# Convolution kernels of a state-space layer: four groups at four column positions of the array

### What does this kernel compute?

```python
y_fwd = _ssm_direction(ug, a_re[0], a_im[0], log_step[0], b_re[0], b_im[0], c_re[0], c_im[0])
y_bwd = jnp.flip(_ssm_direction(jnp.flip(ug, axis=1), a_re[1], ...), axis=1)
y = (y_fwd + y_bwd).reshape(bsz, s, SSM_WIDTH) + d.astype(f32) * uf
```

### Which lines change?

The tile positions of the four groups' outputs change: group j of a batch writes PSUM rows 32j to 32j + 15 (column position j of the array), and all four groups share one block of columns. The matmuls are issued with the real or imaginary part outermost and the group inside it. Copies, skip addition and store then cover all 128 partitions, half of whose rows are unused; the scratch in DRAM has 32 rows per group, and the skip table is laid out alike.

```diff
+TAP_ROWS = P // QG
-        kk = ub[0:SC, 0:QG * TAPS * SC].rearrange("p (g n) -> p g n", g=QG)
+        kk = ub[:, 0:TAPS * SC]
-        sk = [v[0:SC, 4 * QG * SC:5 * QG * SC].rearrange("p (g c) -> p g c", g=QG) for v in small]
+        sk = [v[:, 4 * QG * SC:4 * QG * SC + SC] for v in small]
-                sp.dma_start(sk[q % 2], skip_d[:, g]).then_inc(k_in[q % 2], 16)
+                sp.dma_start(sk[q % 2], skip_d[:, q]).then_inc(k_in[q % 2], 16)
-                        sp.dma_start(kernel_scratch[:, QG * q:QG * q + QG], kk).then_inc(k_stored, 16)
+                        sp.dma_start(kernel_scratch[QG * q:QG * q + QG].rearrange("g c n -> (g c) n"), kk)\
+                          .then_inc(k_stored, 16)
-                        act.copy(kk[:, :, (L - 1) * SC:], ps[0:SC, 0].rearrange("p (g n) -> p g n", g=QG))\
-                           .then_inc(k_out, 1)
-                        act.copy(kk[:, :, 0:(L - 1) * SC], ps[0:SC, 1].rearrange("p (g n) -> p g n", g=QG)
-                                 [:, :, 0:(L - 1) * SC]).then_inc(k_out, 1)
+                        act.copy(kk[:, (L - 1) * SC:], ps[:, 0, 0:L * SC]).then_inc(k_out, 1)
+                        act.copy(kk[:, 0:(L - 1) * SC], ps[:, 1, 0:(L - 1) * SC]).then_inc(k_out, 1)
-                        tap0 = kk[:, :, (L - 1) * SC:L * SC]
+                        tap0 = kk[:, (L - 1) * SC:L * SC]
-                for j in range(QG):
-                    o = slice(j * P, j * P + SC)
-                    for ri in range(2):
-                        pe.matmul(ps[0:SC, 0, o], bk[q % 2][:, ri, j], ck[q % 2][:, ri, j], start=(ri == 0), stop=(ri == 1))
-                    o = slice(j * P + SC, (j + 1) * P)
-                    for ri in range(2):
-                        pe.matmul(ps[0:SC, 0, o], bk[q % 2][0:64, ri, j], ek[0:64, q % 2, ri, j, 0:(L - 1) * SC],
+                for ri in range(2):
+                    for j in range(QG):
+                        pe.matmul(ps[TAP_ROWS * j:TAP_ROWS * j + SC, 0, 0:SC], bk[q % 2][:, ri, j], ck[q % 2][:, ri, j],
                                   start=(ri == 0), stop=(ri == 1))
-                    o = slice(j * P, (j + 1) * P - SC)
-                    for ri in range(2):
-                        last = pe.matmul(ps[0:SC, 1, o], bk[q % 2][64:128, ri, j], ek[64:128, q % 2, ri, j, SC:L * SC],
-                                         start=(ri == 0), stop=(ri == 1))
+                for ri in range(2):
+                    for j in range(QG):
+                        rows = slice(TAP_ROWS * j, TAP_ROWS * j + SC)
+                        pe.matmul(ps[rows, 0, SC:L * SC], bk[q % 2][0:64, ri, j], ek[0:64, q % 2, ri, j, 0:(L - 1) * SC],
+                                  start=(ri == 0), stop=(ri == 1))
+                        last = pe.matmul(ps[rows, 1, 0:(L - 1) * SC], bk[q % 2][64:128, ri, j],
+                                         ek[64:128, q % 2, ri, j, SC:L * SC], start=(ri == 0), stop=(ri == 1))
                 last.then_inc(k_done, 1)
...
                         sp.dma_start(mm[s * SC:(s + 1) * SC, b % 2],
-                                     kernel_scratch[:, b * GB:(b + 1) * GB, (L - 1 - s) * SC:(2 * L - 1 - s) * SC])\
+                                     kernel_scratch[b * GB:(b + 1) * GB, 0:SC, (L - 1 - s) * SC:(2 * L - 1 - s) * SC]
+                                     .rearrange("g c n -> c g n"))\
                           .then_inc(w_in[b % 2], 16)
...
-        kernel_scratch = dram("kernel_scratch", [SC, SG, TAPS * SC])
+        kernel_scratch = dram("kernel_scratch", [SG, TAP_ROWS, TAPS * SC])
```

More of the change, by code:

```diff
@@ L1907, in per_state @@
         return np.ascontiguousarray(v.reshape((P,) + v.shape[2:]))
-    skip = np.zeros((SC, SG, SC), np.float32)
+    skip = np.zeros((QG, TAP_ROWS, SG // QG, SC), np.float32)
     for c in range(SC):
-        skip[c, :, c] = x["ssm_d"].reshape(SG, SC)[:, c]
+        skip[:, c, :, c] = x["ssm_d"].reshape(SG // QG, QG, SC)[:, :, c].T
+    skip = skip.reshape(P, SG // QG, SC)
     w_in = x["attn_w_in"][0]
```

### Where does the old version spend its time?

The page is one execution under the profiler, slowest core; times in us unless marked ns, Lnnn a source line. Parts: engine busy times, 40 slices in busy tenths (PEclk is TensorE's granted clock), DMA queues, the critical chain, the costliest instruction groups (busy, mean ns, idle before and its releaser), DMA issues. The chain is left out here.

```text
span 2488.1 us, 36669 instructions
## 1 busy us (share of the span) xinstructions
PE 2285.6 (92%) x13930; PEld 1888.7 (76%) x13930; DVE 1120.8 (45%) x2358; ACT 815.1 (33%) x2038; POOL 886.4 (36%) x1326
## 2 busy tenths in 40 slices
PE   4999999999999999999999969979699996759798
PEld 3788888888788888888888848857588775747677
DVE  6233334434444434433343424543356896844433
ACT  4233333333333333333333332232343221242222
POOL 0775665556666666641111113220011111402200
PEclk9999999999999999999999989989899998879999
DMA  4123222223222222221222158765455454954333
GB/s 160 47 67 93 86 79 79 88 84 95 90 81 79 79 79 79 87 80 58 87 58 76 33 186 285 253 215 169 177 160 165 143 146 128 256 165 138 134 141 119
DMA packets 146748, 300.08 MB, mean 121 GB/s; under 512 B 31504, under 2 KB 85648, under 8 KB 143248
## 3 DMA queue, kind: packets, MB, share of 16 engines
q1 hardware_dynamic: 146576, 297.76, 38.3%
HBM read 179.44 MB, written 86.80 MB: 107 GB/s over the span
## 5 line engine op out<-in xcount | busy, mean ns | idle before, releaser
L875 PE MATMUL att_pj<-hT_hi,att_wh 128*128 128x512 f32 (+1 forms) x1728 | 618.4, 358 | 7.6 <-DVE att_wl L721 7.6
L875 PE MATMUL att_pj<-hT_hi,att_wl 128*128 128x512 f32 (+1 forms) x1728 | 617.5, 357 | 0.0
L875 PE MATMUL att_pj<-hT_lo,att_wh 128*128 128x512 f32 (+1 forms) x1728 | 615.6, 356 | 0.0
L622 POOL TENSOR_TENSOR att_sw<-att_sw,att_rope 128x1280 f32<-128x1280 f32 x48 | 199.4, 4154 | 572.6 <-DMA att_sw<-att_t 572.5
L875 PEld LDWEIGHTS att_pj<-hT_hi,att_wh 128*128 128x128 f32 x1728 | 327.0, 189 | 64.6 <-issue 9.4
L875 PEld LDWEIGHTS att_pj<-hT_hi,att_wl 128*128 128x128 f32 x1728 | 326.8, 189 | 57.6 <-issue 12.9
L875 PEld LDWEIGHTS att_pj<-hT_lo,att_wh 128*128 128x128 f32 x1728 | 327.1, 189 | 51.4 <-issue 5.3
L646 ACT ACTIVATE att_pr<-att_pr,att_stats 128x256 f32<-128x256 f32 (+2 forms) x480 | 219.7, 459 | 223.9 <-DVE att_stats L735 223.9
L681 ACT COPY att_t<-att_pj 128x512 f32<-128x512 f32 (+1 forms) x216 | 110.0, 509 | 400.7 <-PE att_pj L875 400.4
L721 DVE TENSOR_TENSOR att_wl<-att_raw,att_wh 128x1024 fp32r<-128x1024 f32 x72 | 93.4, 1297 | 191.5 <-ACT att_wh L635 191.5
L601 POOL TENSOR_TENSOR att_prod<-att_power,att_ab 128x128 f32<-128x128 f32 x416 | 171.2, 443 | 8.4
(11 more groups left out here) (248 smaller groups left out, 4172.3 us busy)
## 6 DMA issues: line engine op xcount, KB each, us to landing
att_raw<-in_w_att_dram SPq DMA_DIRECT2D x72, 512.0 KB, 3.6
att_sw<-att_t SPq DMA_DIRECT2D x192, 160.0 KB, 4.1
o_scratch<-att_o SPq DMA_DIRECT2D x24, 640.0 KB, 5.7
comb_o<-o_scratch SPq DMA_DIRECT2D x24, 640.0 KB, 6.6
placed_f<-att_place SPq DMA_DIRECT2D x8, 1024.0 KB, 4.5
e_scratch<-att_place SPq DMA_DIRECT2D x8, 1024.0 KB, 4.4
comb_fpre<-placed_f SPq DMA_DIRECT2D x16, 512.0 KB, 5.9
f_scratch<-comb_ft SPq DMA_DIRECT2D x16, 512.0 KB, 3.7
```

What stands on the lines that cost most here:

```text
L622: pool.tensor_tensor(sw[:], sw[:], rope[:, 1], ALU.mult).then_inc(sin_done, 1)
L875: last = pe.matmul(pj[:, c % 3, 0:n], w[:, which, kt], h[:, kt, lo:lo + n], start=(r == 0), stop=(r == CHUNK_MMS - 1))
```

### How fast was the old version?

| | before |
|---|---|
| time, median of 3 runs | 2488.1 us (2483.01 to 2488.16) |
| span of the profiled execution | 2488.1 us |
| TensorE busy over the span | 2285.6 us (92%) |
| VectorE busy over the span | 1120.8 us (45%) |
| TensorE busy in 2010 to 2040, 2040 to 2070 us | 30.00 of 30, 30.00 of 30 |
| TensorE busy in 1980 to 2010 us | 30.00 of 30 |
| VectorE busy in the same three windows | 26.85, 27.13, 27.41 |
| granted TensorE clock there | 1.00 of full speed |

### What happened to the run time?

Run time went down by 0.57%.

The kernel takes 2472.05 us after the change (median of 4 runs, 2470.17 to 2474.10) against 2486.93 us before (median of 4 runs, 2483.01 to 2488.16): a ratio over the runs of 0.9943, 95% interval 0.9929 to 0.9957 (10.7 to 17.7 us). By the medians it is 14.9 us less.

A forecast was written before the change was run, and what follows sets the result against it. TensorE was taken to set the front stage's pace until VectorE's scan becomes its end; 15 us kept gives 2488 - 15 = 2473 us, 8 in 10 within 2465 to 2483, with 0.83 for faster by over 0.2%.

The forecast's parts named there:

- A batch falls to about 0.7 us, since column positions overlap as row halves do.: TensorE's convolution-kernel batches between projection chunks: four column positions overlap like the two row halves, 2.76 us to 0.7 us.
- lets them overlap too: Matmul order within a TensorE batch: the four groups sit on four column positions, in an order that allows overlap.
- TensorE ends 33 us earlier.: TensorE in the front stage: 16 batches each save 2.07 us, 33 us in all, not all of it kept.
- The scan caps the gain at 12 us of TensorE's, and 15 are kept.: Front stage's end: VectorE's scan ends it after TensorE gains about 12 us; next stage starts near 2077, against 2091.9.
- half a microsecond was estimated: Start of the next stage: with the last store already landed, it could follow the scan's end by half a microsecond.
- A saving of 0.8 us a batch would already give 12 us.: TensorE's batches: saving only 0.8 us per batch, 29%, would already give the 12 us.
- No difference from the scratch layout.: Following stage's reads of the taps' scratch: pieces stay at 64 bytes but spread further apart; no difference expected.
- the wait of 64.5 us for the back stage's loads: Following stage: it waits 64.5 us on its loads before the first matmuls of its groups.
- The slow case: Column positions do not overlap, batches keep 2.76 us, scattered reads lengthen the 64.5 us by a tenth: about 2495 us.

### Why was the prediction right?

It gave 2473 us, within 2465 to 2483; measured were 2472.05 us, against 2486.93 before, a ratio of 0.9943 (0.9929 to 0.9957). The interval of the gain is 10.7 to 17.7 us, so that 15 us forecast and 14.9 us measured lie this close is partly luck.

**The main cause.** Before, TensorE ended the front stage, and 16 batches of convolution kernels held it for 2.76 us each, 44 us. After the change a batch takes 0.75 us, TensorE ends 19 us earlier, and the stage shrinks by 15.2 us (144.1 to 128.9, from the scan's start to the back stage's first load), because then the scan on VectorE ends it: 128.6 us long before, 128.5 after. That agrees with the measured gain of 14.9 us.

- *A batch falls to about 0.7 us, since column positions overlap as row halves do.* Right in size: 0.75 us. The reason was incomplete: it put the order second, as something that "lets them overlap too". The four positions with the old order gave nothing (2484.96 against 2484.81 us, 2.77 us a batch). The new order without positions gave 2.14 us a batch and 2476.17 us, 0.9968 of the time before. Only both together give 0.75.
- *What the order does* is to take the 128-row, 16-column products out from between the groups. Issued group by group, but with those products in front, a batch still took 0.79 us and the kernel 2472.73 us. So the positions need no particular interleaving; they need to be free of these 128-row, 16-column products in their midst. This agrees with the Trainium skill's page "TensorEngine Tiling (Array Packing)", section Key Properties: "Mode switching requires drain", while different tiles run independently. The runs agree: 0.69 us a group with the switch inside, though each group had its own column position, and 0.79 us for four groups without it. No run changes the row count of these products and nothing else, so that it is their 128 rows, and not their 16 columns, rests on the page's rule and is not shown here.
- *TensorE ends 33 us earlier.* Too much: 19.0. Its waits for the loads of a batch rose from 1.7 to 10.3 us. Behind the three longest waits the granted clock fell to 0.50, and a batch with its projection chunk took 8.0 to 9.15 us in place of 6.41, 4.5 us more in all than was lost this way before. Together these are the missing 13 us. This step, a saving taken over whole without asking whether the loads keep up, did no harm only because the scan takes over first, and that was luck: TensorE's end and its last store came to 125.1 us against the scan's 128.5, where 33 us would have left a margin of over 17.
- *The scan caps the gain at 12 us of TensorE's, and 15 are kept.* Right, and the step that made the number: the back stage's first load followed 0.35 us behind the scan, where half a microsecond was estimated. With 8 more steps than 64 in the scan the stage grew by 12.4 of 12.5 us and the kernel was back at 2484.32 us, 0.9998 of the time before. What was missed is how near the second limit lies: with a quarter of the scan left out the kernel took 2468.27 us, and the stage of its profiled execution was no shorter, 129.5 us, for TensorE waited 16.1 us for loads and its last store ended the stage.
- *A saving of 0.8 us a batch would already give 12 us.* In line: the new order without positions, 0.62 us a batch less, shortened the stage by 9.2 us.
- *No difference from the scratch layout.* Right: alone it gave 1.0002 (0.9992 to 1.0012). But the wait of 64.5 us for the back stage's loads, which the forecast named there, was read wrongly: the listing of a line adds up the waits of the matmuls and of the weight loads for the same transfer, 31.5 and 33.0 us, so TensorE's own wait is half of it. The slow case, in which that wait grows by a tenth, was put at 2495 us, some 3 us too high.

### What carries over to other kernels?

Put small products at different row and column positions of TensorE, but group them by the number of rows they contract: here two 16-column products over all 128 rows in front of each group cost the whole overlap (2.77 us a batch, against 0.79 without them in between). Then cap the saving by what else runs beside that engine: the distance from its end to the next one's (here 12 us, of the 32 that shorter batches offered, plus 3.4 us of a store that drops off the path) gave the result within 1 us. And look at the loads: an engine that gets faster comes earlier to transfers that had been in time.

### What did the hardware show that was not expected?

- TensorE starts matmuls out of program order when they go to different parts of the array. In the old order two forward products, of two records each in the trace, stand ahead of two backward ones. In the kernel with the positions and the old order the records start in turn all the same, forward at 1981.76, backward at 1981.78, forward again at 1981.87. The Trainium skill's page "TensorE: Matmul & The Clock Gate", section Part 3: Packing small matmuls — row/col tiling, calls matmuls "strict FIFO, no reordering"; the starts measured here are not in that order.
- The change between 128-row, 16-column and 64-row, 112-column products is a large part of small batches. In the same kernel it took, from the last 112-column pair to the next 16-column product, 0.18 us (1982.08 to 1982.26) where pairs stand 0.10 us apart, and from the first of these 0.19 us to the next 112-column product. Without positions, taking three such rounds out of a batch saved 0.62 us.
- TensorE's waits for the same loads ranged from 10.3 to 16.1 us over one execution each of four kernels with the same matmuls (as changed, group by group, scan cut, scan longer), and its end from 120.9 to 126.1 us behind the scan's start.
